# A hybrid decoder layer: merge requests moved ahead, the gate read out of PSUM, token halves sharing weight tiles over four banks

## What was changed

Seven edits in one:

1. SyncE asks for `side` of the first half, for prev and for chunks at the first half of the tile before (`load_side`, `prefetch`), for `side` of the second half before the weights. Chunks are asked for one to three tiles before ScalarE uses them, which happens at a new place in pass 3.
2. prev is loaded into `u` in place of `res`, and waits for the merge that last used the slot and for the store of the same rows a pass earlier, not for the slot's last store.
3. ScalarE no longer copies merge tiles: VectorE computes `(side + 1) * bank` into `res` and adds `u`. The bank is free when VectorE has read it (`first_made`, `gated`).
4. Outside the stretch with the mixers, ring entries go round four banks; the two new ones are those of the attention scores.
5. There, a tile of kind silu, conv, gate, first or more (unless it follows a norm or out tile) is multiplied for both halves at once: each weight tile is used for half 0, then for half 1.
6. The first product of a merge pass waits for its operand piece by piece.
7. In the mixers VectorE's denominators move from step 3 to step 2, and ScalarE scales the probabilities before its copies.

The core of the diff (the rest replaces the numbers that semaphores are compared with, for the new counting of emptied banks):

```diff
-            if p == 3 and j >= NJ // 2:
-                seq.append(("chunk", p + 1, 2 * (j - NJ // 2) + c))
+            if p == 3 and j >= 5:
+                seq += [("chunk", p + 1, kk) for kk in ((0,), (1,), (2,), (3,), (4, 5), (6, 7))[2 * (j - 5) + c]]
...
+EMPTIED = {}
+for _d in RING:
+    EMPTIED[_d] = len(EMPTIED) + 1 - sum(1 for _e in EMPTIED if _e[0] == "mul" and TILES[_e[1]].kind in ("first", "more"))
+RINGED_ORDER = list(RING)
+def alone(op, w):
+    return op != "ysum" and (w < SLAB1 or w >= MERGE0 + 4 * NJ)
+def paired(w):
+    return alone("mul", w) and TILES[w].kind in ("silu", "conv", "gate", "first", "more") and TILES[w - 1].kind not in ("norm", "out")
+BANK = [r % 4 if alone(*d[:2]) else r % 2 for r, d in enumerate(RINGED_ORDER)]
+SAME_BANK = [max((q for q in range(max(0, r - 8), r) if BANK[q] == BANK[r]), default=None) for r in range(len(BANK))]
+LAST_ALONE = {b: max(r for r, d in enumerate(RINGED_ORDER) if alone(*d[:2]) and d[1] < SLAB1 and BANK[r] == b) for b in (2, 3)}
...
+        def bank_of(r):
+            if BANK[r] < 2:
+                return ring[:, BANK[r], :]
+            return score[:, BANK[r] - 2, :, :, :].rearrange("p a b c -> p (a b c)")
...
             def load_prev(w):
                 t, b = TILES[w], slot(w)
-                sp.wait_ge(stored[b], stores_before(w))
-                p, j = divmod(w - MERGE0, NJ)
-                if p == 6 and j >= 2:
-                    sp.wait_ge(a_lo_made, 64 + 8 * 3 + j - 1)
-                sp.dma_start(res[:, b, :, :].rearrange("p c t -> p (c t)"),
+                if TILES[w - 2].kind == "more":
+                    sp.wait_ge(merged, BEFORE[w - 2] + 2)
+                sp.wait_ge(stored[b], 16 * ((w - 9) // 2 + 1))
+                sp.dma_start(u[:, b, :, :].rearrange("p c t -> p (c t)"),
...
+            def prefetch(p, j):
+                if p == 3 and j >= NJ // 2:
+                    for kk in range(3 * (j - NJ // 2), min(3 * (j - NJ // 2) + 3, KT)):
+                        load_chunk(4, kk)
+                elif 4 <= p < 6:
+                    for kk in ((0, 1, 2) if j == 0 else (j + 2,)):
+                        if kk < KT:
+                            load_chunk(p + 1, kk)
...
+                    ahead = MERGE0 <= w + 1 < NT
                     if c == 0 and w >= 2 and TILES[w - 1].kind in ("first", "more"):
                         store_upto(w - 1)
+                    if c == 0 and ahead:
+                        load_side(w + 1, 0)
+                        if TILES[w + 1].kind == "more":
+                            load_prev(w + 1)
+                    if c == 0 and p >= 3:
+                        prefetch(p, j)
                     if c == (3 if w == 0 else 1):
                         if w >= 2:
                             store_upto(w - 1)
                         if j == NJ - 1 and -1 <= p < 3:
                             for cc in range(2):
                                 load_half(p + 1, cc)
+                        if ahead:
+                            load_side(w + 1, 1)
                         if w + 3 < NT:
                             load_w(w + 3)
-                        if MERGE0 <= w + 1 < NT:
-                            load_sides(w + 1)
-                            if TILES[w + 1].kind == "more":
...
-                    pe.wait_ge(a_lo_made, splits(p, c))
+                    if (w - MERGE0) % NJ:
+                        pe.wait_ge(a_lo_made, splits(p, c))
                     hi, lo = a_of(p)
                 else:
                     hi, lo = h[c // 2 if t.name == "dt" else t.slab]
-                cols = slice(c % 2 * HALF, (c % 2 + 1) * HALF)
+                halves = (0, 1) if paired(w) else (c,)
                 for kk in range(KT):
+                    if w >= MERGE0 and (w - MERGE0) % NJ == 0:
+                        pe.wait_ge(a_lo_made, splits(p, c) - KT + kk + 1)
                     for step, (wv, hv) in enumerate(((w_hi[w % 2], hi), (w_hi[w % 2], lo), (w_lo[w % 2], hi))):
-                        last = nc.tensor.matmul(bank, wv[:, kk, :], hv[:, kk, cols],
-                                                start=(kk == 0 and step == 0), stop=(kk == KT - 1 and step == 2))
-                last.then_inc(multiplied, 1)
+                        for e in halves:
+                            last = nc.tensor.matmul(bank_of(RING["mul", w, e]), wv[:, kk, :], hv[:, kk, e % 2 * HALF:(e % 2 + 1) * HALF],
+                                                    start=(kk == 0 and step == 0), stop=(kk == KT - 1 and step == 2))
+                            if kk == KT - 1 and step == 2:
+                                last.then_inc(multiplied, 1)
...
+            def wait_bank(r):
+                q = SAME_BANK[r]
+                if q is not None:
+                    was = RINGED_ORDER[q]
+                    kind = TILES[was[1]].kind if was[0] == "mul" else was[0]
+                    if kind in ("first", "more"):
+                        pe.wait_ge(first_made if kind == "first" else gated, BEFORE[was[1]] + was[2] + 1)
+                    else:
+                        pe.wait_ge(evacuated, EMPTIED[was])
+                elif RINGED_ORDER[r][1] >= MERGE0:
+                    pe.wait_ge(prev_biased, UNITS - G)
             def ringed(op, w, c):
                 r = RING[op, w, c]
-                bank = ring[:, r % 2, :]
-                if r >= 2:
-                    pe.wait_ge(evacuated, r - 1)
+                bank = bank_of(r)
+                if op == "mul" and paired(w) and c == 1:
+                    return
+                wait_bank(r)
+                if op == "mul" and paired(w):
+                    wait_bank(r + 1)
...
-                    nc.scalar.activation(v, bank, ACT.Copy).then_inc(evacuated, 1)
...
+                if i == 3 and 0 <= n + 1 < UNITS:
+                    normalise_probabilities(n + 1)
                 if i == 3 and n + 2 < UNITS:
                     copies(n + 2)
-                if i == 3 and 0 <= n + 1 < UNITS:
-                    normalise_probabilities(n + 1)
...
-                    elif t.kind == "first":
+                    elif t.kind in ("first", "more"):
                         g, s, count = side_half(w, c)
-                        dve.wait_ge(evacuated, r + 1)
+                        if c == 0:
+                            dve.wait_ge(stored[b], stores_before(w))
                         dve.wait_ge(side_loaded[s], count)
-                        nc.vector.scalar_tensor_tensor(o, side[:, s, :], 1.0, v, ALU.add, ALU.mult).then_inc(merged, 1)
-                    elif t.kind == "more":
-                        g, s, count = side_half(w, c)
-                        dve.wait_ge(evacuated, r + 1)
-                        dve.wait_ge(side_loaded[s], count)
-                        nc.vector.scalar_tensor_tensor(v, side[:, s, :], 1.0, v, ALU.add, ALU.mult).then_inc(gated, 1)
-                        dve.wait_ge(gated, BEFORE[w] + c + 1)
-                        dve.wait_ge(prev_loaded[b], prevs(w))
-                        nc.vector.tensor_tensor(o, o, v, ALU.add).then_inc(merged, 1)
+                        dve.wait_ge(multiplied, r + 1)
+                        nc.vector.scalar_tensor_tensor(o, side[:, s, :], 1.0, bank_of(r), ALU.add, ALU.mult).then_inc(
+                            first_made if t.kind == "first" else gated, 1)
+                        if t.kind == "more":
+                            dve.wait_ge(gated, BEFORE[w] + c + 1)
+                            dve.wait_ge(prev_loaded[b], prevs(w))
+                            nc.vector.tensor_tensor(o, o, v, ALU.add).then_inc(merged, 1)
...
-                if i == 3 and 0 <= n + 1 < UNITS:
+                if i == 2 and 0 <= n + 1 < UNITS:
                     denominators(n + 1)
```

More of the change, by code:

```diff
@@ L521, in trunk @@
         prev_loaded = [st.sem(f"prev{b}_loaded") for b in range(2)]
-        gated, merged, out_made = st.sem("merge_gated"), st.sem("merged"), st.sem("out_made")
+        first_made, gated, merged, out_made = [st.sem(n) for n in ("first_made", "merge_gated", "merged", "out_made")]
         in_loaded = [st.sem(f"attention_in{b}_loaded") for b in range(2)]
@@ L572, in unit @@
             return n % G, n // G % 2, n % 2, n // G
-        def merged_before(w):
-            p, j = divmod(w - MERGE0, NJ)
-            return 48 * (p // 4) + 2 * (NJ * (p % 4) + j)
         def half_done(eng, g):
             w, c = MERGE0 + g // 2, g % 2
-            if TILES[w].kind == "out":
-                eng.wait_ge(out_made, BEFORE[w] + c + 1)
-            else:
-                eng.wait_ge(merged, merged_before(w) + c + 1)
+            made = {"first": first_made, "more": merged, "out": out_made}[TILES[w].kind]
+            eng.wait_ge(made, BEFORE[w] + c + 1)
         def side_half(w, c):
@@ L624, in store @@
                 else:
-                    sp.wait_ge(merged, merged_before(w) + 2)
+                    sp.wait_ge(first_made if t.kind == "first" else merged, BEFORE[w] + 2)
```

(5 more changed lines are left out.)

58 lines of the change are left out of this document (26 added, 32 removed).

## The computation

```python
h = rms_norm(x, norm_w) * (1 + scale[:, None]) + shift[:, None]
q, k, v, z_a, z_m, xbc, dt_raw, g_a, g_b = jnp.split(h @ w_in, ...)
y_a = (sliding_window_attention(q, k, v, ...) * silu(z_a)) @ w_attn_proj      # window 128, sinks, relative bias
xbc = silu(causal_depthwise_conv(xbc, conv_w, conv_b))                          # width 4
y   = ssd_chunked(...) + d_skip * xs;  y = group_rms_norm(y * silu(z_m))        # Mamba-2 scan, chunks of 128
y_b = y @ w_ssm_proj
merged = sigmoid(g_a) * y_a + sigmoid(g_b) * y_b
return x + gate[:, None] * (merged @ w_out)
```

## Baseline

| | |
|---|---|
| median of 3 runs | 3492.34 us (3489.87 to 3494.46) |
| profiled execution | 3493.05 us, its span in the profile 3491.0 us |
| busy share of the span | TensorE 88%, its weight loads 69%, ScalarE 49%, VectorE 47%, GpSimd 15% |
| mean granted TensorE clock | 0.941 |
| traffic | 455.61 MB, mean 131 GB/s |

### Its profile

How to read it: one execution, slowest core, us unless ns; L and a number is a source line. 1 busy time by engine, 2 the same in 40 slices (tenths; PEclk the granted TensorE clock), 3 DMA queues, 4 the chain that set the end, 5 groups by cost and what they waited for, 6 DMA issues and landing times.

```text
span 3491.0 us, 41063 instructions
## 1 busy us (share of the span) xinstructions
PE 3081.7 (88%) x14966; PEld 2400.1 (69%) x14966; DVE 1627.8 (47%) x2598; ACT 1693.2 (49%) x3402; POOL 513.6 (15%) x535
## 2 busy tenths in 40 slices
PE   2499999999999889999999999989897877778688
PEld 1376788888887667777777777767675656556567
DVE  4621222566312455555788855466666562222231
ACT  1537422344213996555666656566556562111122
POOL 0000000000000322222122232323222230000000
PEclk7599999999999999999999999999999888888899
DMA  5212233323333443444444444456666553445443
GB/s 182 90 53 78 86 96 97 95 88 95 97 97 110 130 128 126 136 138 134 128 136 138 134 127 152 132 181 189 190 201 203 171 169 111 127 127 160 131 153 105
DMA packets 329302, 455.61 MB, mean 131 GB/s; under 512 B 25312, under 2 KB 236816, under 8 KB 328080
## 3 DMA queue, kind: packets, MB, share of 16 engines
q1 hardware_dynamic: 325424, 451.77, 41.6%
q10 hardware_dynamic: 3680, 1.22, 0.1%
HBM read 314.21 MB, written 138.69 MB: 130 GB/s over the span
## 4 chain that ended last, share of the span: by engine, by line
PE 64%; ACT 9%; DMA 8%; DVE 7%; issue 5%; SPq 2%; POOL 1%; DVEq 0%; ACTq 0%; POOLq 0%
PE trunk_psum_ring L805 55%; DMA res<-scr_m 3%; DMA a_lo<-scr_y 2%; DMA h_lo<-scr_y 2%; DVE w_lo L1191 1%; PE trunk_psum_y L900 1%; PE trunk_psum_score L853 1%; DVE res L1216 1%; PE trunk_psum_st L907 1%; PE trunk_psum_y L901 1%; DMA a_lo<-scr_attn 1%; ACT sc L1076 1%; PE trunk_psum_av_cb L919 1%; ACT L974 1%; ACT w_hi L945 1%
## 5 line engine op out<-in xcount | busy, mean ns | idle before, releaser
L805 PE MATMUL trunk_psum_ring<-h_hi,w_hi 128*128 128x512 f32 x3232 | 1327.1, 411 | 103.7 <-DVE h_lo L1257 34.2
L805 PE MATMUL trunk_psum_ring<-h_lo,w_hi 128*128 128x512 f32 x3232 | 1280.9, 396 | 0.0
L805 PE MATMUL trunk_psum_ring<-h_hi,w_lo 128*128 128x512 f32 x3232 | 1280.1, 396 | 0.0
L805 PEld LDWEIGHTS trunk_psum_ring<-h_hi,w_hi 128*128 128x128 f32 x3232 | 616.2, 191 | 311.5 <-issue 71.8
L805 PEld LDWEIGHTS trunk_psum_ring<-h_lo,w_hi 128*128 128x128 f32 x3232 | 617.1, 191 | 141.8 <-issue 11.9
L805 PEld LDWEIGHTS trunk_psum_ring<-h_hi,w_lo 128*128 128x128 f32 x3232 | 615.1, 190 | 142.1
L1191 DVE TENSOR_TENSOR w_lo<-raw,w_hi 128x1024 fp32r<-128x1024 f32 x217 | 275.2, 1268 | 491.5 <-ACT w_hi L945 491.0
L1216 DVE SCALAR_TENSOR_TENSOR res<-xin,convw,res 128x512 f32<-128x512 f32 x288 | 233.7, 811 | 132.7 <-ACT halo L1011 68.5
L1138 POOL TENSOR_TENSOR xend<-xdt,dec_toend 128x512 f32<-128x512 f32 x64 | 81.5, 1273 | 1105.4 <-DVE xdt L1291 1105.4
L945 ACT ACTIVATE w_hi<-raw 128x1024 fp32r<-128x1024 f32 x217 | 229.5, 1058 | 17.0 <-DMA raw<-in_w_out 5.6
L1220 DVE SCALAR_TENSOR_TENSOR res<-u,res 128x512 f32<-128x512 f32 x96 | 69.9, 728 | 344.5 <-ACT u L992 344.5
(11 more groups left out here) (185 smaller groups left out, 3999.3 us busy)
## 6 DMA issues: line engine op xcount, KB each, us to landing
row<-scr_rowcum SPq DMA_DIRECT2D x64, 512.0 KB, 5.6
raw<-in_w_in_xbc SPq DMA_DIRECT2D x48, 512.0 KB, 4.0
scr_xbc<-res SPq DMA_DIRECT2D x48, 512.0 KB, 4.8
side<-scr_g SPq DMA_DIRECT2D x96, 256.0 KB, 5.4
scr_m<-res SPq DMA_DIRECT2D x48, 512.0 KB, 8.2
raw<-in_w_in_zm SPq DMA_DIRECT2D x32, 512.0 KB, 4.1
scr_zm<-res SPq DMA_DIRECT2D x32, 512.0 KB, 5.1
raw<-in_w_in_g SPq DMA_DIRECT2D x32, 512.0 KB, 4.0
```

The lines of the kernel that those rows point to most:

```text
L805: last = nc.tensor.matmul(bank, wv[:, kk, :], hv[:, kk, cols], start=(kk == 0 and step == 0), stop=(kk == KT - 1 and step == 2))
```

## Timing with the edit

Faster: a run takes 6.3% less time than it did.

| | median us | runs | lowest to highest | ratio to before (95%) |
|---|---|---|---|---|
| before | 3493.4 | 4 | 3489.87 to 3498.01 | |
| after | 3274.35 | 4 | 3264.48 to 3276.55 | 0.9367 (0.9344 to 0.939) |

219 us less; 216 were forecast. The profiled execution of after was the fastest of its four, 3264.48 us with a span of 3262.4, so sums made in the two profiles come out some 10 us above the difference of the medians: 228.6.

The account below looks back on a forecast made before the run. The late merge passes were taken as bound by latency, something asking for data late. Terms of 10 + 10 + 40 + 145 + 11 = 216 us off the profiled 3493.05 gave a median of 3276 us, range 3225 to 3346.

Parts of the forecast that it names:

- The merge passes: End of pass 3 and passes 4 to 6: earlier transfers let TensorE run through, 145 us less (bounds 105 and 150).
- The ring: Late passes: late chunk, ScalarE, VectorE, then SyncE's next loads form a loop of at least 15.6 us a tile.
- The rival that the chunks would not come earlier: SyncE's order keeps chunks waiting behind a merge, some 60 us stay in passes 4 and 5: 3336 us; chance 0.10.
- The transfers' rival: Transfers in one burst land late; a tile of passes 4 to 6 takes 13 us, not 11.1: 3321 us; chance 0.14.
- Norm tiles: Slab 0's q and k tiles: four banks end the sums' waits for a bank, 10 us less (bounds 6.6 and 12).
- Pass 7: Last merge pass: four banks let the turn go straight over, 5.9 us turn to turn, 11 us less.
- Mixers to the first merge: Mixer stage to 2316 us: earlier denominators save 0.8 us a stall, 10 us in all (bounds 0 and 33).
- Mixers beside the merge: Mixers from 2316 us: VectorE's waits for prev and side go, plus stalls and clock, 40 us less (bounds 10 and 55).
- Pairs: Tiles whose two halves share weights: weight loads and matmul interval unchanged, 0 gain, bound 26 us either way.
- the slower rival: Bank changes every 0.23 us bring the low clock to paired tiles; with half their matmuls, about 3670 us; chance 0.03.
- Gate out of PSUM: Merge tiles: 96 ScalarE copies removed, but they were hidden already, so 0 us.

Follow-up runs that it names:

- late_chunks: The changed kernel with SyncE's old order of chunks, each asked for where ScalarE wants it, all else kept: 3321.64 us, 0.9509.
- chunks_only: The kernel before, changed only in when chunks are asked for and where ScalarE takes them: 3386.69 us, 0.9693.
- whole_operand: The changed kernel, but a merge pass's first product waits for its whole operand again: 3303.09 us, 0.946.
- two_banks: The changed kernel with two banks everywhere and so without sharing weight tiles between halves: 3292.98 us, 0.9419.
- no_pairs: The changed kernel with four banks, but each half taken alone through its weight tiles: 3275.25 us, 0.9372.
- den_back: The changed kernel with the denominators back in step 3 of the mixers and ScalarE copying before it normalises: 3293.17 us, 0.9442.
- pairs_two_banks: The changed kernel with halves still sharing weight tiles but only two banks everywhere: 3619.55 us, 1.0375, slower than before.

## Review

### Why the prediction came out right

- **The merge passes (145, with 150 as upper bound): 151.5.** The mechanism is shown in both directions. The ring of the earlier trace rows is gone from the chain, chunks alone give 108, and without them 48 come back. The rival that the chunks would not come earlier (3336) is close to what late_chunks measures, 3321.64, but in after they do come earlier. The transfers' rival (3321) failed on its condition: 241 GB/s in pass 5 at a share of 0.72, forecast 0.75, and TensorE has no hole. Each transfer's slack of a tile was enough.
- **How I read the ring was too simple.** I argued as if it held every tile of passes 4 to 6 alike. In before, by TensorE's timeline, the tiles of pass 5 take 12.5 to 17.4 us each (the 18.4 was a mean that holds the late start of pass 6), those of pass 4 13.0 to 15.0, but those of pass 6 11.2: nearly all that pass 6 loses is the 15.5 us that TensorE stands before pass 7. late_chunks shows a lag that grows through a pass and is paid at the start of the next. It has more than one source: TensorE stands before passes 4 to 7 for 4.5, 4.1, 12.5 and 15.5 us in chunks_only, and for 4.5, 3.7, 5.1 and 6.3 in whole_operand. The first two are thus the start with the whole operand, and in the other two something of the rest of the change is missing. The forecast didn't suffer, since it assumed that all the sources go. A forecast for one of them alone would have: for late_chunks I expected 110 us back and got 47.
- **Norm tiles (10): 18.0, the term that was mis-sized.** two_banks shows 16.7 of it to be the banks, in a profiled execution that was slow by 10 us. I put the 6.6 us of visible waits at 12 and stayed below; the stage was in fact 149.2 us long against 139.2 busy, and both the idle time and part of the busy time went. The right way was to count matmuls: 480 of 0.2335 and the short ones, as the stage after runs, 131.2.
- **Pass 7 (11): 9.4,** and 11.1 in no_pairs. Turn to turn 5.92 (5.9), start 1.4 (about 2).
- **Mixers to the first merge (10): 13.4,** with `xdt` next, as said; 2.4 us of `sc` and 24.2 of `xdt` stand where 33.2 of `sc` stood. I took 0.8 us a stall from one place; the step is right in kind, and den_back puts both mixer stages together at 19 to 26, where I had some 15. **Mixers beside the merge (40): 34.4,** of which 16 to 22.5 by earlier side and prev (25 forecast). In the other profiles of kernels that keep this part, the first of these stages takes 1222 to 1229 us and, in all but one, passes 1 and 2 take 156 and 171 us instead of 153 and 168. So up to some 10 us of the two terms are the luck of after's profiled execution; the median holds without them.
- **Pairs (0): 0.** Count and interval did not move. With the weights shared by neighbours this kernel still loads 14966 times for 14966 matmuls. The Trainium skill ("TensorE: Matmul & The Clock Gate", Part 2) says that weights can be loaded once and multiplied with repeatedly; no trace here shows that saving.
- **Clock by bank changes (the slower rival):** 1.00 from 343 to 1061 us with a bank change at every matmul. The Trainium skill ("TensorE: Matmul & The Clock Gate", "A second HAM failure mode: psum-queue depth-cycling") ties its case to small idle times between groups of matmuls; here there are none, and no fall either. Where TensorE did stand at a bank, in pairs_two_banks, the clock was 0.93.
- **Gate out of PSUM (0):** hidden in the passes; a few us in the mixer stages stay open.

By the two profiles the terms came out +8 in the norm tiles, +6.5 in the merge passes, +3.4 in the mixers, -5.6 beside the merge and near nothing elsewhere, in all 12.6 us more than the 216. The medians' 219 is nearer only because after's profiled execution was 10 us faster than its median. That the median's 3274.35 lies so close to 3276 is luck; an error of some 10 us is what the working deserves.

### What to carry to other kernels

When in a stage VectorE, ScalarE and the DMA engines are all under half busy and TensorE's clock is low, follow the chain once round for what is asked for late, and price the repair as the stage's matmuls times their interval; that gave four stages within 2 us each. Don't add up the single repairs: 108 and 103 us apart were 151.5 together. Sharing a weight tile between halves needs banks for both pairs, and brings nothing if the weight loads stay as many; when a wait is removed, look at which input was second, and give the engine other work before it (27 to 32 us here).

### What was not expected of the hardware

- The interval of a matmul of 512 columns stayed at 0.2333 us with its moving operand in one pair of buffers and at 0.227 in the other, whatever else was tried: neither the order of the weights nor the bank moved it. Why the buffers differ stays open.
- Four issues of 512 KB took SyncE 1.90 us and eight of 256 KB 3.77, but the last piece of a pass's operand landed at most 1.4 us sooner.
- Stopping and starting TensorE cost more than the stops: 194 us of idle time made 260 us of length in pairs_two_banks.
